# GpSimd makes the low parts of the first two input-weight groups of layer 1, in VectorE's place

**Profile.** How to read it: one execution, slowest core, us unless ns; L and a number is a source line. 1 busy time by engine, 2 the same in 40 slices (tenths; PEclk the granted TensorE clock), 3 DMA queues, 4 the chain that set the end, 5 groups by cost and what they waited for, 6 DMA issues and landing times.

```text
span 1367.6 us, 27808 instructions
## 1 busy us (share of the span) xinstructions
PE 1073.1 (78%) x11134; PEld 691.7 (51%) x11134; DVE 502.0 (37%) x939; ACT 359.6 (26%) x764; POOL 101.7 (7%) x96
## 2 busy tenths in 40 slices
PE   2688879988896498979989158899984798989880
PEld 0466666544443254545555147796642454545440
DVE  0661313665345132223323464116824222322223
ACT  1431203555412021112111451205731111111111
POOL 2100000000100200000000223420001000000001
PEclk9899989999998699999999667999996899999995
DMA  9977566862655589998997542219006699999953
GB/s 289 294 199 209 193 260 206 316 238 95 193 210 215 209 338 336 399 367 345 389 360 280 183 109 77 63 62 327 29 3 275 260 390 381 390 384 384 388 222 104
DMA packets 89289, 340.87 MB, mean 249 GB/s; under 512 B 13722, under 2 KB 50664, under 8 KB 66662
## 3 DMA queue, kind: packets, MB, share of 16 engines
q1 hardware_dynamic: 61478, 292.98, 58.3%
q0 software_dynamic: 9568, 25.94, 6.0%
q10 hardware_dynamic: 18144, 20.47, 4.7%
HBM read 313.23 MB, written 26.13 MB: 248 GB/s over the span
## 4 chain that ended last, share of the span: by engine, by line
PE 41%; DMA 29%; DVE 12%; issue 6%; ACTq 5%; ACT 4%; POOL 1%; SPq 1%; DVEq 0%; POOLq 0%
DMA big<-hbuf 20%; PE bank L802 9%; PE bank L891 6%; PE bank L938 5%; PE bank L800 5%; ACTq L1316 4%; PE bank L880 3%; DMA ring<-in_w_mod_dram 3%; PE bank L922 3%; PE bank L773 3%; PE bank L755 3%; PE bank L841 2%; DMA h_t<-in_w_up_dram 2%; DMA ring<-in_w_up_dram 2%; PE bank L904 1%
## 5 line engine op out<-in xcount | busy, mean ns | idle before, releaser
L938 PE MATMUL bank<-ring,big 128*32 128x256 f32 x3520 | 250.4, 399 | 8.3 <-DMA h_t<-in_w_up_dram 3.2
L938 PEld LDWEIGHTS bank<-ring,big 128*32 128x32 f32 x3520 | 130.8, 115 | 87.3 <-issue 23.5
L802 PE MATMUL bank<-ring_parts,h_t_parts 128*128 128x384 f32 (+3 forms) x512 | 151.1, 375 | 29.6 <-DVE ring_parts L564 18.1
L1799 DVE COPY big<-big 32x1024 f32 (+1 forms) x78 | 85.6, 1098 | 109.2 <-issue 50.9
L802 PEld LDWEIGHTS bank<-ring_parts,h_t_parts 128*128 128x128 f32 x512 | 101.6, 207 | 43.9 <-issue 29.4
L1809 DVE TENSOR_TENSOR big<-big,bank 64x256 f32<-64x256 f32 x74 | 31.3, 423 | 243.2 <-ACT big L1305 243.2
L922 PE MATMUL bank<-ring,big 128*32 128x256 f32 x1760 | 109.9, 392 | 0.0
L1305 ACT ACT_TABLE_LOAD x37 | 47.5, 1283 | 230.4 <-issue 197.2
L904 PE MATMUL bank<-cst,big 32*128 32x32 f32 x608 | 51.8, 225 | 57.7 <-DVE big L1799 57.6
L802 PE MATMUL bank<-ring_parts 128*128 128x384 f32 (+3 forms) x256 | 95.4, 373 | 0.0
L773 PE MATMUL bank<-cst,h_tok 128*128 128x128 f32 x368 | 57.1, 301 | 46.5 <-ACT h_tok L1113 31.7
(11 more groups left out here) (212 smaller groups left out, 1346.3 us busy)
## 6 DMA issues: line engine op xcount, KB each, us to landing
ring<-in_w_mod_dram SPq DMA_DIRECT2D x24, 2048.0 KB, 9.9
ring<-in_w_gate_dram SPq DMA_DIRECT2D x24, 2048.0 KB, 18.7
ring<-in_w_up_dram SPq DMA_DIRECT2D x24, 2048.0 KB, 16.3
ring<-in_w_down_dram SPq DMA_DIRECT2D x24, 2048.0 KB, 14.1
big<-hbuf ACTq DMA_DIRECT2D x82, 128.0 KB, 11.7
hbuf<-big ACTq DMA_DIRECT2D x296, 32.0 KB, 8.1
ring<-in_w_in_dram SPq DMA_DIRECT2D x6, 1536.0 KB, 9.5
hbuf<-zeros SPq DMA_DIRECT2D x3, 2816.0 KB, 24.4
```

Of the source, the lines that this page charges most:

```text
L802: mm = pe.matmul(dst[:, lo:n], h[:, k, i * P:(i + 1) * P], w[:, k, lo:n], **flags)
L938: mm = pe.matmul(gu[32 * j:32 * j + 32, 0:256], hgt[:, k, :], w[:, k, 256 * (j % 2):256 * (j % 2) + 256], start=(k == 0), stop=(k == KD - ...
L1799: dve.tensor_copy(hg[0:BLOCK, :].rearrange("r (k p) -> r k p", k=KD), hg_ring[0:BLOCK, at].rearrange(by_row, k=KD)).then_inc(hg_ready[l], 1)
```

**Timings so far.**

| what | before |
|---|---|
| time, median of 3 (lowest to highest) | 1369.07 us (1368.25 to 1374.71) |
| profiled execution: its time, its span | 1369.37 us, 1367.6 us |
| busy in the whole span: PE, DVE, ACT, POOL | 1073.1, 502.0, 359.6, 101.7 us |
| 40 to 60 us: PE, DVE, ACT busy; granted clock | 11.76, 13.62, 10.43 us; 0.82 |
| 60 to 80 us: PE, DVE, ACT busy; granted clock | 13.86, 17.07, 12.17 us; 1.00 |
| 80 to 100 us: PE, DVE, ACT busy; granted clock | 19.79, 12.93, 3.88 us; 1.00 |

**Task.**

```python
h = rms_norm(x, norm_attn[l]) * (1.0 + sc1) + sh1
hc = rms_norm(xc, norm_attn[l]) * (1.0 + csc1) + csh1
...
qa, ka, va, qb, kb, vb, qc, kc, vc = split_proj(h @ w_in)
qa_c, ka_c, va_c, qb_c, kb_c, vb_c, qc_c, kc_c, vc_c = split_proj(hc @ w_in)
```

**Patch.** In the first layer the low parts of groups F and D are made by GpSimd. F stands in its program after the stores of the bias windows and before the waits for the first modulation and the lambda sums; D stands after the four loads of the bias windows and before the first `mod_load`. VectorE still makes A, B, C and E, and waits for the four halves of F and D before A, since the semaphore counts the halves in order.

```diff
@@ VectorE
                 modulated(0)
-                if l == 0:
-                    low_parts(dve, l, "F")
                 modulated(1)
...
-                if LOW_BY_VECTOR[l]:
-                    low_parts(dve, l, "D")
                 for t in range(2, TILES):
                     gqa_rows(t)
                 if LOW_BY_VECTOR[l]:
+
+                    dve.wait_ge(w_split[l], 4)
                     low_parts(dve, l, "A")
@@ GpSimd
                 if l == 0:
+                    low_parts(pool, l, "F")
                     pool.wait_ge(mod_done, 1)
                     pool.wait_ge(lam_dots, 1)
...
-                if not LOW_BY_VECTOR[l]:
-                    for g in IN_ITEMS[1:]:
-                        low_parts(pool, l, g)
+                for g in "D" if LOW_BY_VECTOR[l] else IN_ITEMS[1:]:
+                    low_parts(pool, l, g)
                 if l == 0:
                     mod_load(1)
```

**Forecast.** The prediction took a relay between TensorE, ScalarE and VectorE, up to F of tile 3, to bound the kernel. F's late start added 1.3 us and moving D nothing, for a forecast of 1370.4 us, range 1367 to 1374 us.

**Outcome.** Slower: a run takes 0.77% more time than it did.

Over ten executions each, the changed kernel took 1378.81 us (median; 1371.67 to 1383.95) against 1368.66 us (1363.85 to 1376.38): the ratio is 1.0077, 95% interval 1.0052 to 1.0101, or 7 to 14 us. 1370.4 us had been predicted.

A forecast was written before the change was run, and what follows sets the result against it.

The forecast's parts named there:

- GpSimd's two subtractions for group F start at 50.46 us as before: First layer: ScalarE's high half sets the start of F's two 4.75 us subtractions; F of tile 0 starts 2.4 us later.
- VectorE, rid of F's low parts, is free about 2 us earlier for its small work: First layer, before tile 0's row work: 4.49 us leave VectorE, but row work must still await F's product and its square.
- The late product: F of tile 0 ends near 63.1 us, 2.4 us late, so tile 0's row work begins 1.3 us late.
- The relay of TensorE, ScalarE and VectorE: First layer, F of tiles 0 to 3: engines wait on each other in turn, carrying the 1.3 us delay to everything behind.
- Moving D brings nothing and costs nothing: First layer, group D: frees 4.5 us of VectorE where TensorE no longer waits; halves ready near 83 and 88 us; 0 us.
- The path to a slower end: Start and later input products lose 7 us to low clock and GpSimd and VectorE slowing each other: 1376.5 us; slower-end chance 0.04.

**Why the prediction was wrong.**

The main cause: while a GpSimd subtraction runs, VectorE's casts and its two-input operations that work from on-chip memory (SBUF) alone stand still until it ends, and the change laid its four GpSimd subtractions of 4.6 us on just those VectorE instructions that TensorE waits for. The cast and the subtraction of tile 3's activation took 8.75 us instead of 1.66, and those of tile 1 9.57 instead of 1.65. With GpSimd's D work put off until VectorE had done tile 3, 8.6 of the 12.55 us lost by the end of the products F and D were gone; and two subtractions on GpSimd that nobody needs, added to the kernel before, cost 9.06 us at the same place. These runs show the cause for group D. For group F it is read from the lengths in the trace: the kernel in which VectorE no longer stood still there also got F's low halves later, so no run separates the two.

Point by point:

- GpSimd's two subtractions for group F start at 50.46 us as before, with the two halves of F's low parts ready near 55.2 and 59.95 us: right. The start was 50.47, the product F of tile 0 began at 55.12 and ended at 62.75 (63.1 forecast). The first matmuls ran at the low clock, and this hid the late second half: TensorE waited only 0.25 us for it.
- VectorE, rid of F's low parts, is free about 2 us earlier for its small work: this step failed. Relieved of 4.49 us of work, VectorE ended the activation of tile 1 at 60.76 us instead of 57.95. The late product, forecast to set the delay, was not the last wait: it was ready at 62.75, and ScalarE, held up behind VectorE, squared it only at 64.05. The row work of tile 0 began 2.9 us late (counted from VectorE's copy ahead of the first activation tile), where 1.3 had been forecast: the delay's size and what set it were both wrong.
- The relay of TensorE, ScalarE and VectorE carries the delay to F of tile 3 and everything behind it: right, and this is why every microsecond in which VectorE stood still counted. VectorE's instructions between the two pairs of GpSimd subtractions kept their lengths.
- Moving D brings nothing and costs nothing: the second half of this failed, and it is the largest miss. D's halves were on time (about 84.3 and 88.95 us, with F of tile 3 only begun at 90.09). But the forecast put the cost of the move at nothing: it looked at when D's halves would be ready and not at what VectorE was doing meanwhile: the last activation, for which TensorE was waiting. That cost 7.09 us, and 2.56 us more because TensorE, idle for 8.68 us, found its clock at 0.50.
- The path to a slower end named both mechanisms, engines that slow each other and a low clock, with 1376.5 us. It took the low clock to come with the wait for F's second half, which was 0.25 us, where it came behind the 8.68 us before F of tile 3; it gave both together a round 7 us, for which no row stood, and a slower end 4 chances in 100. In the traced execution both took place.
- Behind these products 12.55 us shrank to 10.80, mostly because the clock was higher in two later stretches. The same two stretches were shorter (7.1 to 7.4 and 5.7 us, against 7.6 to 8.3 and 7.3) in all three traced kernels in which TensorE had waited 8.7 us at F of tile 3, and in none of the others; why stays open.

A sign of it stood in the trace of the kernel before, in its second layer, where GpSimd already makes low parts. VectorE's timeline there, and GpSimd's:

```profile
815.49 0.41 DVE L1405 TENSOR_TENSOR h_tok<-bank,cst 128x256 f32<-128x256 f32 x1
815.82 0.41 DVE L1406 TENSOR_TENSOR h_tok<-bank,cst 128x256 f32<-128x256 f32 x1
816.26 3.76 DVE L1515 TENSOR_TENSOR h_tok<-h_tok 128x512 f32<-128x512 f32 x1
820.18 1.47 DVE L1467 TENSOR_SCALAR ring<-bank,modcol 128x128 f32<-128x128 f32 x4 [0.16 <-DVE h_tok L1515]
821.68 3.02 DVE L1471 CAST h_t_parts<-ring 128x512 fp32r<-128x512 f32 x1
```

```profile
814.96 9.46 POOL L564 TENSOR_TENSOR ring_parts<-ring,ring_parts 128x2048 fp32r<-128x2048 f32 x2 [2.11 <-ACT ring_parts L1138]
```

L1515 takes 0.69 us and L1471 0.43 us elsewhere. Under GpSimd's pair they take 3.76 and 3.02. Of the operations next to them with an input in PSUM (`bank`), L1405 and L1406 keep their 0.41 us, and the four of L1467 take 1.47 us against 1.37. The forecast took GpSimd's duration from this place and did not look at its neighbour on VectorE.

The Trainium skill, page "SBUF — State Buffer", section "Who interferes with whom", calls this an exclusive lock on a pair of ports that the two engines share: whichever starts first has it "for the whole instruction; the other **fully blocks** (not throttle)". By its list, casts and copies in a two-port mode contend, so do operations with two inputs in SBUF against a GpSimd instruction that reads SBUF, and reductions do not. This case's traces agree on each: 3.35 us for the 0.43 us cast, 5.40 for the 1.23 us subtraction, 0.69 unchanged for the reduction, and 2.20 in place of 5.40 us for the subtraction once GpSimd's instruction was a quarter as long.

**What to carry to other kernels.**

Before work goes to GpSimd, list what VectorE executes during that stretch: any of it that works from SBUF alone may wait for the whole GpSimd instruction, and if another engine waits for VectorE there, idle GpSimd is not free at all. Such a wait shows as a longer busy time and not as idle time, so compare the length of the same instruction with and without a neighbour. If the work has to be on GpSimd, start it behind VectorE's urgent instructions or cut it in short instructions: each of the two took back 8.6 of the 12.55 us lost by the end of the products F and D here, though neither made the kernel faster than it had been. Short instructions have a price: GpSimd's first half of F came 1.7 us later by them, and the product F of tile 0, now waited for, made the row work 2.97 us late.

**What the runs showed of the hardware.**

- A tiny instruction is held as well as a large one: a TENSOR_SCALAR of 128x8 elements took 2.05 us in place of 0.17. Not all are: a TENSOR_SCALAR of 128x1 kept its 0.15 us among GpSimd's short instructions, a RECIPROCAL of 128x8 its 0.20 us and a TENSOR_REDUCE of 128x512 its 0.69 us.
- GpSimd gives way between two instructions that wait in its queue: the cast of tile 3, under its first D half, ended 0.3 us after that half, and only the subtraction met the second.
- Cut in instructions of 128x512, GpSimd's subtractions of one group took 11.1 to 11.7 us against 9.2 in long ones; eight times the shortest, 1.26 us, is 10.1, and the rest is taken to be its own waits for VectorE.
- TensorE's granted clock was 0.67 in the 4 us in which it was wholly idle and 0.50 to 0.55 in the 8 us behind, which made 72 matmuls 2.56 us longer.
